# Launch of a two-block transformer kernel: x and the first weight unit loaded in alternating 256 KB pieces, with another split of the first casts, squares and low parts over the engines

### Which function is being tuned?

```python
h = h + 0.5 * swiglu(rms_norm(h, ffn1_norm[l]), ffn1_w1[l], ffn1_w3[l], ffn1_w2[l])
u = rms_norm(h, mix_norm[l])
...
```

### Which lines change?

Before the first weight unit only the eight gain columns of `vec` are loaded. Then x and weight unit 0 are loaded in turns, each piece 256 KB: slice 0, piece 0, slice 1, slice 2, piece 1 and so on; weight unit 1, the rest of `vec` and two other tables follow. ScalarE multiplies each slice by its gain into `uhi` and casts each weight piece; VectorE takes the low parts of slices and pieces in the same order, then that of weight unit 1. ScalarE squares the slices into a buffer after it has cast weight unit 1, and VectorE adds the squares up after that. GpSimd takes no low parts any more. TensorE waits in unit 0 for a quarter of the weights before every second slice, and takes the sums of squares before slice 2 of unit 1 rather than before slice 1.

```diff
             def ffn1(up, down):
-                jobs = {(0, 1): load_x, (0, 17): trig_to_dram, (0, 18): drive_from_dram, (1, 5): drive_to_dram,
+                jobs = {(0, 1): late_loads, (0, 17): trig_to_dram, (0, 18): drive_from_dram, (1, 5): drive_to_dram,
...
-                        if i < tiles:
+                        if nb + i == 0:
+                            first_loads(up[0])
+                        elif i < tiles:
                             load(nb + i, 0, up[m0 + i], UNIT)
...
-            sp.dma_start(vec[:, :], A["vec"]).then_inc(vec_in, 16)
-
-            def load_x():
-                for k in range(KD):
-                    sp.dma_start(x[:, k, :], A["xT"][k * P:(k + 1) * P, :]).then_inc(x_in[k], 16)
+            def first_loads(src):
+
+                sp.dma_start(vec[:, 0:KD], A["vec"][:, 0:KD]).then_inc(vec_first, 16)
+                for q in range(4):
+                    cols = slice(q * S, (q + 1) * S)
+                    sp.dma_start(x[:, 2 * q, :], A["xT"][2 * q * P:(2 * q + 1) * P, :]).then_inc(x_in[2 * q], 16)
+                    sp.dma_start(raw[0][:, cols], src[:, cols]).then_inc(piece_in[q], 16)
+                    sp.dma_start(x[:, 2 * q + 1, :], A["xT"][(2 * q + 1) * P:(2 * q + 2) * P, :])\
+                        .then_inc(x_in[2 * q + 1], 16)
+
+            def late_loads():
+                sp.dma_start(vec[:, KD:], A["vec"][:, KD:]).then_inc(vec_in, 16)
                 sp.dma_start(aup[:, :], A["aup"]).then_inc(aup_in, 16)
                 sp.dma_start(lam_row[:, :, :], A["lam_rows"]).then_inc(row_in, 16)
...
         def _(pool):
-            low(0)
-            low(1)
             inverse_root()
...
         def _(act):
-            act.wait_ge(vec_in, 16)
-            act.wait_ge(const_made, 1)
+            def first_high():
+
+                act.wait_ge(vec_first, 16)
+                act.activation(first_gain[:, :], vec[:, VECS["ffn1_norm"]:VECS["ffn1_norm"] + KD], ACT.Copy)\
+                    .then_inc(gain_kept, 1)
+                act.wait_ge(gain_kept, 1)
+                for k in range(KD):
+                    act.wait_ge(x_in[k], 16)
+                    act.activation(uhi[:, k, :], x[:, k, :], ACT.Identity, scale=first_gain[:, k:k + 1])\
+                        .then_inc(first_hi, 1)
+                    if k % 2 == 0:
+                        q = k // 2
+                        cols = slice(q * S, (q + 1) * S)
+                        act.wait_ge(piece_in[q], 16)
+                        act.activation(whi[0][:, cols], raw[0][:, cols], ACT.Copy)\
+                            .then_inc(piece_hi if q < 3 else w_hi, 1)
+
+            def first_square():
+
+                for k in range(KD):
+                    act.activation(first_squares[:, k, :], x[:, k, :], ACT.Square).then_inc(first_sq, 1)
+                act.wait_ge(vec_in, 16)
+                act.wait_ge(const_made, 1)
...
         def _(pe):
+                    if pieces and k % 2 == 0:
+                        pe.wait_ge(*((piece_lo, k // 2 + 1) if k < KD - 2 else (w_lo, 1)))
...
-            rooted_first = {}, {1: [sum_squares], 5: [spread_roots]}
+            rooted_first = {}, {2: [sum_squares], 5: [spread_roots]}
...
         def _(dve):
             then(dve.memset(acc[:, :], 0.0))
+            dve.wait_ge(vec_first, 16)
+            for k in range(KD):
+                dve.wait_ge(first_hi, k + 1)
+                dve.scalar_tensor_tensor(out=ulo[:, k, :], in0=x[:, k, :], scalar=vec[:, VECS["ffn1_norm"] + k:
+                                                                                      VECS["ffn1_norm"] + k + 1],
+                                         in1=uhi[:, k, :].bitcast(F32), op0=ALU.mult, op1=ALU.subtract)\
+                    .then_inc(u_ready, 1)
+                if k % 2 == 0:
+                    q = k // 2
+                    cols = slice(q * S, (q + 1) * S)
+                    dve.wait_ge(*((piece_hi, q + 1) if q < 3 else (w_hi, 1)))
+                    dve.tensor_tensor(out=wlo[0][:, cols], in0=raw[0][:, cols], in1=whi[0][:, cols].bitcast(F32),
+                                      op=ALU.subtract).then_inc(piece_lo if q < 3 else w_lo, 1)
+            low(1)
+            for k in range(KD):
+                dve.wait_ge(first_sq, k + 1)
+                then(dve.tensor_tensor(out=acc[:, :], in0=acc[:, :], in1=first_squares[:, k, :], op=ALU.add))
             dve.wait_ge(vec_in, 16)
-            for k in range(KD):
-                dve.wait_ge(x_in[k], 16)
-                square_in(k)
-                prepare(gain_of("ffn1_norm"), k)
             dve.wait_ge(const_made, 1)
             root()
```

More of the change, by code:

```diff
@@ L209, in build @@
         conv_src = put("conv_src", [P, 2, S], at=at_kb(84))
+        first_squares = put("first_squares", [P, KD, S], at=at_kb(64))
+        first_gain = put("first_gain", [P, KD], at=at_kb(80))
         cos_all = put("cos_all", [P, T5, C5], at=at_kb(80))
@@ L290, in build @@
         vec_in = sem("vec_in")
+        vec_first = sem("vec_first")
+        gain_kept = sem("gain_kept")
+        piece_in = [sem(f"piece_in{q}") for q in range(4)]
+        piece_hi = sem("piece_hi")
+        piece_lo = sem("piece_lo")
+        first_hi = sem("first_hi")
+        first_sq = sem("first_sq")
         x_in = [sem(f"x_in{k}") for k in range(KD)]
@@ L555, in _ @@
         def _(pool):
[L556 to L559, removed]
             steps = Tally(pool_step)
@@ L626, in high @@
                 s = nb % 2
-                act.wait_ge(raw_landed[s], 16 * (nb // 2 + 1) + 16 * it)
+                act.wait_ge(raw_landed[s], 16 * (nb // 2 + s) + 16 * it)
                 if not (isinstance(it, int) and nb + 2 * it < 2):
@@ L853, in ffn1 @@
                     for i in range(tiles + KD):
-                        high(nb + i, 0, UNIT if i < tiles else tiles * P)
+                        if nb + i == 0:
+                            first_high()
+                        else:
+                            high(nb + i, 0, UNIT if i < tiles else tiles * P)
+                        if nb + i == 1:
+                            first_square()
                         if 2 <= i < tiles + 2:
@@ L880, in product, with unit @@
                 return pe.matmul(dst, wl, hi, start=False, stop=last)
-            def unit(nb, it, K, M, hi, lo, ready=None, between={}):
+            def unit(nb, it, K, M, hi, lo, ready=None, between={}, pieces=False):
                 s = nb % 2
-                pe.wait_ge(w_lo, nb + 1 + 2 * it)
+                if not pieces:
+                    pe.wait_ge(w_lo, nb + 1 + 2 * it)
                 if not (isinstance(it, int) and nb + 2 * it < 2):
@@ L945, in up_turn @@
                                  u_tile if alone and j == 0 and h == 0 else None,
-                                 rooted[j] if alone and h == 0 else {})
+                                 rooted[j] if alone and h == 0 else {}, alone and nb + j == 0)
                     def down_turn(it):
@@ L1453, in ffn1 @@
                     for i in range(tiles):
-                        if nb + i == 0:
-                            dve.wait_ge(w_lo, 2)
                         up_tile(nb + i, 0, i, inv_first, widths[nb + i + 2])
```

### What does the profiler show before the change?

One profiled execution on the slowest core, in us unless ns is written; L12 is line 12 of the kernel. 1 busy time (PEld: TensorE's weight loads), 2 busy tenths in 40 slices (PEclk: granted clock), 3 DMA queues, 4 the chain that ended last, 5 costly groups with the idle time before them and its releaser, 6 DMA issues.

```text
span 1926.5 us, 21588 instructions
## 1 busy us (share of the span) xinstructions
PE 1866.9 (97%) x8628; PEld 1488.7 (77%) x8628; DVE 1249.3 (65%) x1669; ACT 524.8 (27%) x472; POOL 56.2 (3%) x69
## 2 busy tenths in 40 slices
PE   4999999999999999999999999989999999999997
PEld 3788888778878878888888888866678788788875
DVE  6865477767655487544344779967875788726874
ACT  1323322123332221221222211138861122111210
POOL 2000000000000000000000000002210000000000
PEclk9999999999999999999999999999999999999998
DMA  4222442464111332222232224222123322223221
GB/s 155 106 85 92 147 171 71 121 219 157 67 67 55 110 120 88 95 96 82 98 108 72 82 88 153 88 99 96 58 69 123 136 88 87 82 93 110 79 69 71
DMA packets 47558, 195.04 MB, mean 101 GB/s; under 512 B 6529, under 2 KB 14977, under 8 KB 32641
## 3 DMA queue, kind: packets, MB, share of 16 engines
q1 hardware_dynamic: 47488, 194.10, 29.5%
HBM read 181.23 MB, written 12.85 MB: 101 GB/s over the span
## 4 chain that ended last, share of the span: by engine, by line
PE 68%; issue 20%; DVE 10%; ACT 1%; DMA 0%; SPq 0%; DVEq 0%; POOLq 0%; POOL 0%; ACTq 0%
PE bank L878 21%; PE bank L880 20%; PE bank L879 20%; DVE wlo L1215 2%; PE xb L1140 2%; DVE acc L1208 1%; DVE uhi L1245 0%; DVE squares L1671 0%; PE xb L1086 0%; DVE win L1600 0%; DVE ulo L1246 0%; PE bank L982 0%; PE xb L1076 0%; PE bank L983 0%; PE bank L984 0%
## 5 line engine op out<-in xcount | busy, mean ns | idle before, releaser
L878 PE MATMUL bank<-uhi,whi 128*128 128x512 f32 x1560 | 627.2, 402 | 29.6 <-DVE ulo L1246 25.6
L880 PE MATMUL bank<-uhi,wlo 128*128 128x512 f32 x1560 | 620.2, 398 | 0.0
L879 PE MATMUL bank<-ulo,whi 128*128 128x512 f32 x1560 | 620.2, 398 | 0.0
L630 ACT ACTIVATE whi<-raw 128x2048 fp32r<-128x2048 f32 (+3 forms) x179 | 302.8, 1692 | 1111.1 <-PE bank L880 1088.3
L1215 DVE TENSOR_TENSOR wlo<-raw,whi 128x2048 fp32r<-128x2048 f32 (+3 forms) x177 | 356.5, 2014 | 85.5 <-ACT whi L630 82.9
L878 PEld LDWEIGHTS bank<-uhi,whi 128*128 128x128 f32 x1560 | 295.0, 189 | 105.8 <-issue 23.6
L880 PEld LDWEIGHTS bank<-uhi,wlo 128*128 128x128 f32 x1560 | 295.0, 189 | 72.0
L879 PEld LDWEIGHTS bank<-ulo,whi 128*128 128x128 f32 x1560 | 295.3, 189 | 70.9 <-issue 1.4
L878 PE MATMUL bank<-hhi,whi 128*128 128x512 f32 x528 | 210.2, 398 | 4.4 <-DVE hlo L1268 4.4
L879 PE MATMUL bank<-hlo,whi 128*128 128x512 f32 x528 | 210.0, 398 | 0.0
L880 PE MATMUL bank<-hhi,wlo 128*128 128x512 f32 x528 | 209.9, 398 | 0.0
(11 more groups left out here) (381 smaller groups left out, 1861.9 us busy)
## 6 DMA issues: line engine op xcount, KB each, us to landing
raw<-in_up SPq DMA_DIRECT2D x66, 1024.0 KB, 4.8
raw<-in_win SPq DMA_DIRECT2D x16, 1024.0 KB, 4.9
raw<-in_wout SPq DMA_DIRECT2D x8, 1024.0 KB, 4.7
raw<-in_down1a SPq DMA_DIRECT2D x8, 768.0 KB, 4.4
tab<-tab_kept SPq DMA_DIRECT2D x4, 1536.0 KB, 8.6
raw<-in_down2a SPq DMA_DIRECT2D x8, 768.0 KB, 4.4
raw<-in_down3a SPq DMA_DIRECT2D x8, 768.0 KB, 4.2
raw<-in_down1b SPq DMA_DIRECT2D x8, 640.0 KB, 3.9
```

What stands on the lines that cost most here:

```text
L630: act.activation(whi[s][:, 0:width], raw[s][:, 0:width], ACT.Copy).then_inc(w_hi, 1)
L878: pe.matmul(dst, wh, hi, start=first, stop=False)
L879: pe.matmul(dst, wh, lo, start=False, stop=False)
L880: return pe.matmul(dst, wl, hi, start=False, stop=last)
```

### How long did it take before?

| | |
|---|---|
| time, median of 3 runs | 1928.63 us (1928.36 to 1929.06) |
| profiled execution, its own time | 1928.26 us |
| its span in the profile | 1926.5 us |
| PE busy | 1866.9 us (97%) |
| DVE (VectorE) busy | 1249.3 us (65%) |
| ACT (ScalarE) busy | 524.8 us (27%) |
| POOL (GpSimd) busy | 56.2 us (3%) |

### What was expected?

TensorE was taken as the bound behind the launch, the change shortening the wait before it. Unit 0 would end at 20.6 instead of 41.06 us, the rest merely shifting: 1928.6 - 20.4 = 1908.2 us, range 1905.5 to 1912.0.

### Did it help?

The kernel now needs 0.86% less time.

| | before | after |
|---|---|---|
| time, median of 4 runs each | 1928.49 us | 1911.67 us (1909.41 to 1913.90) |
| ratio | | 0.9914 (95% interval 0.9897 to 0.9931) |
| profiled execution, its own time | 1928.26 us | 1913.90 us |
| its span | 1926.5 us | 1912.2 us |
| TensorE's first product | 20.93 us | 6.98 us |

The kernel is faster by 16.8 us, 0.9%. Of the forecast 20.4 us, 3.6 are missing. In the profiled executions the span shrank by 14.3 us and the start of unit 2 moved by 14.6, so the difference lies in the first 40 us. The four times of the kernel after stand in two pairs, 1909.4 and 1909.5, and 1913.9 twice; the trace is of one of the longer two.

The account below looks back on a forecast made before the run.

Parts of the forecast that it names:

- a longer slow start of TensorE: TensorE's first products in unit 0: forecast twelve near 0.43 us, 5.1 us in all; more slow ones named the likelier miss.
- VectorE is slow at launch because of GpSimd: Launch before the change: VectorE's add on x takes 4.89 us beside GpSimd's low parts; pace returns when GpSimd ends at 19.7.
- the forecast's slow case: At launch, VectorE's operations stay at 4.7 us without GpSimd: twelve end near 62 us, total about 1950 us; chance of slower 0.02.
- TensorE starts at about 7.0 us and ends unit 0 at 20.6: Unit 0: first slice and piece land near 3.5 us; twelve slow products take 5.1 us, 36 others 8.4; ends 20.4 us sooner.
- The low part of its weights is ready at about 17.6 and the eight adds at 23.4, just when TensorE reaches the sums: Unit 1: weights' low part ready at about 17.6 us, adds at 23.4, as TensorE reaches the sums.
- Unit 1 keeps its length: Unit 1 on TensorE: 48 products with the roots still take 13.1 us, near 0.235 each, as before the change.
- The sum, 20.4 us: Whole kernel: unit 0 ends 20.4 us sooner and everything behind merely shifts, so 1928.6 becomes 1908.2 us.

### Why the direction and most of the size were right, and a fifth of the forecast was missing

The main cause of the measured gain is the new split of the work at launch. Before, VectorE squared, added, cast and took the low part of every slice of x, 2.64 us a slice, and two of its operations ran beside GpSimd's low parts at 4.89 and 4.61 us. Now ScalarE squares and casts, the adds come later, GpSimd takes no low parts, and VectorE's operations on a slice of x or a piece of weights take 0.69 to 0.75 us. With this split alone, x still loaded behind two weight units, the kernel took 1914.27 us against 1928.43, 14.2 us less. With the new order of loads alone it took 1923.29, 5.1 us less. The sum of the two, 19.3 us, is what the change gives once a wait that it brought is taken out: 19.4 us (1909.01) with four of the eight adds of squares left out, a probe that changes the norm and no remedy.

Which part of the split carries how much was not run apart. In the trace of the kernel before, the two operations beside GpSimd are 8.3 us longer than the same operations behind it (4.89 and 4.61 against 0.70 and 0.50); that leaves some 6 of the 14.2 us for the shorter work on a slice. This is an estimate, not shown.

The measured 1911.67 us lies 0.3 us inside the forecast range of 1905.5 to 1912.0, and that is luck: it is the middle of two pairs of runs, 1909.4 and 1913.9, and a second set of four runs of the same kernel had a median of 1914.52, outside the range. The forecast had named a longer slow start of TensorE as the likelier miss; the miss lay elsewhere.

Step by step (unit 2 is the third weight unit; its first product on TensorE marks the end of the launch):

- **VectorE is slow at launch because of GpSimd: right.** With the old split and the new loads, the two operations that met GpSimd's low parts took 4.61 and 4.91 us, those before and behind them 0.49 to 0.75. With GpSimd's low parts gone none is slow, so the forecast's slow case did not come, in which VectorE stays at 4.7 us an operation and the time is about 1950 us. The Trainium skill, "SBUF — State Buffer", section "Who interferes with whom", says that VectorE and GpSimd share one pair of ports, which is held for a whole instruction while the other engine blocks. By that rule one VectorE operation ends with each GpSimd operation, and the trace agrees: beside GpSimd's two low parts, 9.74 us together, VectorE got two operations through, of 4.61 and 4.91 us.
- **TensorE starts at about 7.0 us and ends unit 0 at 20.6: right in the number, by two misses that cancel.** It started at 6.98 (and at 6.52 to 7.21 in the traces of four other runs with the new loads and split). But the first slice and the first weight piece reached ScalarE at 4.04 and 5.48 us and not near 3.5, and the table load of 1.28 us, which the forecast put behind them, ran at 0.81 us, before either had landed. Twelve products were about 0.43 us apart, up to 12.24, as forecast, and 36 at 0.234 end at 20.7; the four other traces have 6 to 13 slow ones.
- **"The low part of its weights is ready at about 17.6 and the eight adds at 23.4, just when TensorE reaches the sums": this step failed.** They were ready at 20.0 and 25.7. Weight unit 1, now behind all of x, reached ScalarE at 15.77 us instead of about 13.3 (17.6 less a cast and a low part); in four other traces it came at 15.96 to 16.98. The forecast had the adds and TensorE meet at 23.4 without any slack, so the delay became idle time of TensorE, 2.12 us.
- **"Unit 1 keeps its length": failed for the same reason, and cost more than the wait.** Behind the wait TensorE ran at the lower clock for 6.9 us (granted 0.51). The bill: wait 2.12; the sums of squares, eight small matmuls, with the step to the next product 1.62 instead of 0.84, 0.78 more; twelve products in 5.26 us (27.42 to 32.68) instead of 2.81 at 0.234, 2.45 more. Together 5.35 us. With half the adds left out and nothing else changed, unit 2 begins 5.83 us sooner, 0.46 of which was there at TensorE's first product: 5.37 us. That matches the bill, but for some 0.2 us of one slow product fewer at the start.
- **The sum, 20.4 us: right for the launch without that wait, not for the change.** Leaving half the adds out moved unit 2 from 54.20 to 33.79 us, just 20.4. The change itself moved it by 14.6 and 13.6 us in two traces. In times the shortfall was 3.6 us at first and 6.5 us in a second set of runs of the same kernel (1914.52 against 1928.43).

So the new order of loads, worth 5.1 us alone, gave nothing measurable on top of the split: 1914.52 us with it, 1914.27 without, in runs side by side, and unit 2 at 39.62 and 40.62 us in two traces with it, 39.94 without. It brings TensorE's first product from 13.20 to 6.98 us, and TensorE spends the lead waiting for a sum that hangs on weight unit 1, the transfer that the new order puts off. The two shorter runs of the first set, near 1909.4, do not fit that and stay unexplained. Taking the sums two slices later, with all work kept, gave most of it back: unit 2 began at 35.47 us, and the kernel took 1910.54 us, 18.1 less than the kernel before beside it on another chip.

Why did the unit land late? The windows of 2 us, before and then after (us from and to, length, PE, PEld, DVE, ACT and POOL busy, PEclk, DMA share, GB/s):

```profile
2.00:4.00 2.00, 0.00 (x0) 0.00 (x0) 0.00 (x0) 0.00 (x0) 1.53 (x18) 1.00 1.01 302
4.00:6.00 2.00, 0.00 (x0) 0.00 (x0) 0.00 (x0) 0.00 (x0) 0.00 (x0) 1.00 1.02 422
6.00:8.00 2.00, 0.00 (x0) 0.00 (x0) 0.00 (x0) 1.46 (x2) 0.00 (x0) 1.00 0.99 415
```

```profile
2.00:4.00 2.00, 0.00 (x0) 0.00 (x0) 0.00 (x0) 0.30 (x2) 1.54 (x18) 1.00 0.67 233
4.00:6.00 2.00, 0.00 (x0) 0.00 (x0) 0.75 (x1) 1.24 (x2) 0.00 (x0) 1.00 0.77 229
6.00:8.00 2.00, 1.02 (x3) 0.86 (x4) 1.44 (x2) 1.31 (x3) 0.00 (x0) 1.00 1.02 327
```

From 2 to 8 us the queue moved 2 x (302 + 422 + 415) KB, 2.28 MB, before, and 2 x (233 + 229 + 327) KB, 1.58 MB, after: 0.70 MB less, 1.7 us at 410 GB/s. That is most of the 2.4 us by which the unit was late; the forecast had no term for a slower start of the queue. The two kinds of source in turns are not the main reason. The new split with x still behind both weight units loads weight unit 0 in four pieces of 256 KB too, but with no slice of x between them, and its windows show a slow start as well:

```profile
2.00:4.00 2.00, 0.00 (x0) 0.00 (x0) 0.00 (x0) 0.30 (x2) 1.53 (x18) 1.00 0.63 181
4.00:6.00 2.00, 0.00 (x0) 0.00 (x0) 0.00 (x0) 0.00 (x0) 0.00 (x0) 1.00 0.96 307
6.00:8.00 2.00, 0.00 (x0) 0.00 (x0) 0.00 (x0) 0.00 (x0) 0.00 (x0) 1.00 0.95 365
```

That is 1.71 MB, 0.57 MB less than before; the six traces with x and weights in turns have 1.53 to 1.68 MB. What this kernel and the changed one share is a first weight unit in pieces, and a first load of 4 KB (the gain columns) where the kernel before has 218 KB (all of `vec`); which of the two does it was not tried.

### What carries over to other kernels?

When a launch is pulled forward, follow the second input as well as the first: here the first product came 14 us sooner, and the next meeting point of the engines, a sum that hung on a transfer now further back in the queue, became the bound. Price a wait of TensorE by its length and by the clock behind it: a wait of 2.1 us cost 5.4 us here, while waits of 0.8 and 1.2 us cost about their length. And test two halves of a change apart: alone they gave 14.2 and 5.1 us, but together they met a new wait that ate about as much as the smaller one.

### What did the runs show of the hardware?

- After idle stretches of 2.12 and 2.66 us before the sums TensorE's granted clock was 0.51 and 0.54 for the next 7 us, the level of 1.2 GHz; after stretches of 0.78 to 1.79 us it stayed at 1.00 (0.78 and 1.79 before unit 1, 1.21 before the sums, 1.63 before unit 2). The Trainium skill, "TensorE: Matmul & The Clock Gate", section "What's actually happening", says that the clock is passed at 1.2 or 2.4 GHz by how busy the engine has recently been; the two spacings, 0.43 and 0.234 us, agree.
- The first products after launch (twelve in the trace of the change) are 0.43 us apart as well, but the clock column reads 1.00 there (in the kernel before too: ten matmuls in 20 to 25 us). The column did not show that first slow stretch; the spacing of the products did.
- Behind the start of unit 2 the program is the same in all these kernels, yet their traces took 1870.7 to 1874.9 us for it (span less start: 1926.5 - 54.20 = 1872.3 before, 1904.5 - 33.79 = 1870.7 with half the adds, 1915.5 - 40.62 = 1874.9 for the change's second trace). Differences of 2 to 4 us between single runs are thus no evidence on the launch; the start of unit 2 in the trace is the sharper measure.
